# Sums of later log gates in each prefix block: seven small matmuls on TensorE, or a row through memory and VectorE

## Chip, cores and metric

The kernel runs on the 8 cores of one Trainium2 chip. Every core computes its own 256 of the 2048 prompt positions, one decode sample and one copy of the shared memory keys; no core talks to another. The metric is the device time of the slowest core in microseconds.

## What is computed

The reference is one step of a hybrid decoder trunk: short gated convolution and mLSTM, memory cross-attention, SwiGLU, each with an RMS norm. What matters here is the mLSTM state that each chunk hands on, with `lf` the log of the forget gate and `ig` the input gate:

```python
b = jnp.cumsum(lf, axis=-1)
b_last = b[..., -1]
a = b_last[..., None] - b + ig            # log weight of each position in the new state
m_new = jnp.maximum(b_last + m, jnp.max(a, axis=-1))
decay = jnp.exp(b_last + m - m_new)
s = jnp.exp(a - m_new[..., None])
C_new = decay[..., None, None] * C + jnp.einsum('bhs,bhsv,bhsd->bhvd', s, v, k)
n_new = decay[..., None] * n + jnp.einsum('bhs,bhsd->bhd', s, k)
```

`b_last - b` at a position is the sum of `lf` over all later positions of its chunk. The kernel takes 256 positions as one chunk, two tiles of 128 positions (TT = 2) by 4 heads, so a block has 8 columns of 128 log gates, and for each column it needs the sums over later rows.

## The kernel before

Each core first rebuilds the state in front of its own positions from the blocks of 256 positions that come before it: seven prefix blocks c = 0 to 6 (NPRE = 7), the same seven steps on every core, with blocks that don't exist masked by columns of constants (C_VALID, C_NEG). Then it works on its own block (gates, q, k, v, the heads, attention, the feed-forward layers).

A prefix block on TensorE is six groups (ORDER, two token tiles by three column groups of 336 or 352), each of 24 matmuls: 8 slices k of the input by three products of high and low halves (L594 to L596). Four PSUM banks go round among the groups. VectorE's kv_out(c, i) empties the bank of group i (L1434, and for groups 0 and 1 also the gate columns into `gts`, L1431 and L1433), and TensorE takes a bank again when it is empty. The inputs of the next block are split by ScalarE (x_high, L1041) and VectorE (x_low, L1416): slices 0 to 3 of block c+1 early in block c, slices 4 to 7 when group 5 of block c has freed their slots.

The recurrence of a block runs beside that. ScalarE makes softplus of the gates (block_soft, L1069 to L1073); VectorE makes `lf` (log_forget, L1443 and L1445); TensorE multiplies the 128x128 triangle `later` with the 128x8 `lf` into a side bank (chain_sums, L608); VectorE adds the input gates and the totals to it and takes a maximum (weights_log, L1451 to L1458); GpSimd reduces over partitions (block_total, L510; block_top, L515); VectorE makes the exponents (L1465 to L1470), ScalarE exp (block_exp, L1077), VectorE the weighted values `sv` (weighted, L1480 and L1481), TensorE the outer products into two side banks (outer, L616), and VectorE the new state (new_states, L1487).

The order on each engine is written out by hand. On TensorE a table `steps` says at which half group of which block chain_sums(b) and outer(b) stand: place (c, 2i+1) is after slice 3 of group i, (c, 2i+2) after the group. On VectorE the loop over c lists kv_out, exponents, weighted, log_forget, new_states, weights_log and x_low in order; block 1 has an order of its own. On ScalarE each block is x_high of slices 0 to 3, block_exp(c-1), block_soft(c), x_high of slices 4 to 7, then the squares of the next tokens (tok_squares, block_r). In block 2 both engines also split the first pieces of the later weights (high and low, L1011 and L1392), in block 3 they add squares of the core's own tokens (own_square, own_add), in block 6 they normalise these (own_high, L1102; own_scale, L1516 and L1521), and the first unit behind the blocks, the gates, waits for the last of them.

SP issues nearly all loads, in one written order; ScalarE's own queue carries only `rows_d`/`rows_b` (the same way through memory, in the later heads) and half of the last store.

Of the kernel before, what the change touches and what calls it, by code (L numbers as in the profile page):

```python
# [13 lines left out]
F32 = mybir.dt.float32  # L14
F32R = mybir.dt.float32r
ALU = mybir.AluOpType
# [126 lines left out]
def trunk(nc, x_pre, x_tok, x_own, mem_x, mem_tok, w_kv, w_st, head0, head1, head2, head3, mats_d, kvb_d, st_conv, st_c, st_n, st_m, kc_d, vc_d,  # L143
          y, o_fin, o_mk, o_mv):
    with ExitStack() as ctx:
        def tensor(where, name, shape, dt=F32):
            return where.enter_context(nc.sbuf_tensor(name, shape, dt))

        def sems(names):
            return [ctx.enter_context(nc.semaphore(n)) for n in names.split()]  # L150
# [3 lines left out]


        rows_d = nc.dram_tensor("rows_d", (1, HEADS * OWN), F32, kind="Internal").ap()
        cst = tensor(ctx, "cst", [P, NCST])
        mats = tensor(ctx, "mats", [P, 4 * P + HEADS * HEADS])
        ident, ones, later, maskneg = (mats[:, i * P:(i + 1) * P] for i in range(4))
# [11 lines left out]
        state = fin[:, 0:F_C].rearrange("p (h d) -> p h d", h=HEADS)  # L171
        c_dec = fin[:, F_C:F_N].rearrange("p (h d) -> p h d", h=HEADS)
        n_dec = fin[:, F_N:F_PCONV]
        small = tensor(ctx, "small", [P, 264])


        with ExitStack() as one:
# [74 lines left out]
        mrows = mrows_all[0:HEADS]  # L252
        xt = tensor(ctx, "xt", [P, 2, WH])
        sq = tensor(ctx, "sq", [P, 512])

        cursor = [0]

        def cut(n):
            cursor[0] += n
            return small[:, cursor[0] - n:cursor[0]]  # L260
# [1 line left out]
        r_col = cut(2 * TT).rearrange("p (b t) -> p b t", b=2)  # L262
        r_ln = cut(2 * TT).rearrange("p (b t) -> p b t", b=2)
        tok_ss = cut((NPRE + 1) * TT).rearrange("p (b t) -> p b t", t=TT)
        gts = cut(TT * 8).rearrange("p (t g) -> p t g", t=TT)
        soft = cut(TT * HEADS).rearrange("p (t h) -> p t h", t=TT)
        lf = cut(TT * HEADS).rearrange("p (t h) -> p t h", t=TT)
        lw = cut(TT * HEADS).rearrange("p (t h) -> p t h", t=TT)
        pm = cut(HEADS)
        top = cut(2 * HEADS).rearrange("p (b h) -> p b h", b=2)  # L270
        total = cut(2 * TT * HEADS).rearrange("p (b c) -> p b c", b=2)
# [32 lines left out]
            "w_hi_done w_lo_done wg_hi_done wg_lo_done xp_hi_done xp_lo_done tok_squared xp_used")  # L304
        tok_first = ring("tok_first", TT)
        tok_loaded = ring("tok_loaded", 2)
        kv_done, kv_evac, mem_diag, r_done, gates_in, soft_done, lf_done, suf_done, pm_done = sems(
            "kv_done kv_evac mem_diag r_done gates_in soft_done lf_done suf_done pm_done")
        top_done, total_done, ex_pre, ex_done, sv_done, outer_done, state_done = sems(
            "top_done total_done ex_pre ex_done sv_done outer_done state_done")  # L310
        set_up, v_step, a_step, p_step = sems("set_up v_step a_step p_step")
# [21 lines left out]
        def col(c):  # L333
            return cst[:, c:c + 1]

        def after(eng, s, n):
            if n > 0:
                eng.wait_ge(s, n)
# [240 lines left out]
        def _(pe):  # L579
# [19 lines left out]
                elif i == NG - 1:  # L599
                    mm.then_inc(xp_used, 1)  # L600

            def chain_sums(b):

                if b == 0:
                    pe.wait_ge(mats_loaded, 16)
                pe.wait_ge(lf_done, b + 1)
                both = lf.rearrange("p t h -> p (t h)")
                pe.matmul(b5[:, 0:8], later, both, start=True, stop=True).then_inc(suf_done, 1)  # L608

            def outer(b):  # L610

                pe.wait_ge(sv_done, b + 1)
# [48 lines left out]

            steps = {}
            for b in range(NPRE):
                places = [(1, 5), (1, 11)] if b == 0 else [(1, 12), (2, 7)] if b == 1 else [(b, 7), (b + 1, 5)]
                for place, step in zip(places, (chain_sums, outer)):
                    steps.setdefault(place, []).append((step, b))
            for c in range(1, NPRE):
                for i in range(NG):

# [317 lines left out]
        def _(act):  # L987
# [78 lines left out]
            def block_soft(c):  # L1066

                act.wait_ge(gates_in, TT * c + TT)
                st(act.activation(soft, gts[:, :, HEADS:2 * HEADS], ACT.Abs))  # L1069
                st.settle()  # L1070
                st(act.activation(soft, soft, ACT.Exp, scale=-1.0))
                st.settle()
                act.activation(soft, soft, ACT.Ln, bias=1.0).then_inc(soft_done, 1)  # L1073

            def block_exp(b):
                act.wait_ge(ex_pre, b + 1)
# [303 lines left out]
        def _(v):  # L1380
# [38 lines left out]
            def kv_out(c, i):  # L1419

                t, (c0, c1, c2) = ORDER[i][0], GROUPS[ORDER[i][1]]
                v.wait_ge(kv_done, NG * c + i + 1)
                if i == 0:
                    v.wait_ge(r_done, c + 1)
                    if c == 0:
                        v.wait_ge(kvb_loaded, 16)
                    after(v, outer_done, c - 1)
                bank, r = kv_bank(c, i), r_col[:, c % 2, t:t + 1]
                if c1 > c2:
                    high, low = (bank[:, c2 - c0 + j * 2 * HEADS:c2 - c0 + (j + 1) * 2 * HEADS] for j in range(2))  # L1430
                    st(v.scalar_tensor_tensor(out=gts[:, t], in0=high, scalar=r, in1=cst[:, C_GB:C_GB + 2 * HEADS], op0=ALU.mult, op1=ALU.add))  # L1431
                    st.settle()
                    v.scalar_tensor_tensor(out=gts[:, t], in0=low, scalar=r, in1=gts[:, t], op0=ALU.mult, op1=ALU.add).then_inc(gates_in, 1)  # L1433
                v.scalar_tensor_tensor(out=kvp[:, c % 2, t, c0:c2], in0=bank[:, 0:c2 - c0], scalar=r,  # L1434
                                       in1=kv_bias[:, c0:c2], op0=ALU.mult, op1=ALU.add).then_inc(kv_evac, 1)

            def log_forget(c):

                v.wait_ge(soft_done, c + 1)
                v.wait_ge(gates_in, TT * c + TT)  # L1440
                after(v, suf_done, c)
                after(v, total_done, c)
                st(v.scalar_tensor_tensor(out=lf, in0=gts[:, :, HEADS:2 * HEADS], scalar=0.0, in1=soft, op0=ALU.min, op1=ALU.subtract))  # L1443
                st.settle()
                v.tensor_scalar(lf, lf, col(C_VALID + c), None, ALU.mult).then_inc(lf_done, 1)  # L1445

            def weights_log(b):

                v.wait_ge(suf_done, b + 1)
                after(v, top_done, b)  # L1450
                st(v.scalar_tensor_tensor(out=lw, in0=b5[:, 0:8].rearrange("p (t h) -> p t h", t=TT), scalar=col(C_NEG + b), in1=gts[:, :, 0:HEADS],  # L1451
                                          op0=ALU.add, op1=ALU.add))
                st.settle()

                v.wait_ge(total_done, b + 1)
                st(v.tensor_tensor(lw[:, 0], lw[:, 0], total[:, b % 2, HEADS:2 * HEADS], ALU.add))
                st.settle()
                v.tensor_tensor(pm, lw[:, 0], lw[:, 1], ALU.max).then_inc(pm_done, 1)  # L1458
# [71 lines left out]
            for c in range(1, NPRE):  # L1530
                def extra(i):
                    if c == 2:
                        lows(i + 1)
                    elif c == NPRE - 1:
                        if i == 0:
                            v.wait_ge(tok_squared, NPRE + 1)
                        own_scale(2 * i)
                        own_scale(2 * i + 1)
                        if i == 3:
                            own_scale(KT)  # L1540

                if c == 1:
                    weights_log(0)
                for k in range(4):
                    x_low(c + 1, k)
                    if c == OWN_SUM - 1:
                        own_add(k)
                if c == 1:
                    kv_out(c, 0)
                    kv_out(c, 1)  # L1550
                    exponents(0)
                    weighted(0)
                    log_forget(c)
                    kv_out(c, 2)
                    new_states(0)
                    kv_out(c, 3)
                    weights_log(c)
                    kv_out(c, 4)
                else:
                    exponents(c - 1)  # L1560
                    kv_out(c, 0)
                    weighted(c - 1)
                    kv_out(c, 1)
                    extra(0)
                    log_forget(c)
                    new_states(c - 1)
                    extra(1)
                    kv_out(c, 2)
                    extra(2)
                    weights_log(c)  # L1570
                    kv_out(c, 3)
                    kv_out(c, 4)
                for k in range(4, KT):
                    x_low(c + 1, k)
                    if c == OWN_SUM - 1:
                        own_add(k)
                extra(3)
                kv_out(c, 5)

            def unit(kind, m):  # L1580
                u = AT[kind, m]
# [491 lines left out]
```

## Time and profile before

| | |
|---|---|
| median of 3 runs | 615.44 us (615.17 to 680.39) |
| profiled execution | 614.99 us, of which 613.2 us are the span of its slowest core |
| spans of the 8 cores | 611.5 to 613.2 us |
| TensorE busy | 602.2 us, 98% of the span |
| VectorE busy | 367.4 us, 60% |
| ScalarE busy | 282.2 us, 46% |
| GpSimd busy | 149.4 us, 24% |
| moved by DMA | 97.88 MB, 160 GB/s on average |

A matmul's duration in the records runs to its modelled end, and the next one starts before that; the distance of two starts says what one costs. Times in the rows are microseconds from the start of the span on the slowest core.

### The profile page before, as it was taken

The numbers are of one execution on the slowest core, as the hardware profiler recorded it, in microseconds if no ns is written. First come the engines' busy times: TensorE is split into PE (matmuls) and PEld (weight loads), VectorE is DVE, ScalarE is ACT, GpSimd is POOL, SyncE is SP. The second block draws the span as 40 slices with busy tenths as digits, with TensorE's granted clock in tenths as the row PEclk, the third lists the DMA queues.
The fourth block names the chain that finished last, engine by engine and source line by source line (L and its number), as shares of the span: only waits on it lengthen the run. The fifth ranks groups of instructions, "written<-read, shape, count | busy, mean of one in ns | idle before, by whom it ended". The sixth has DMA issues, their size and how long they took to land.

```text
span 613.2 us, 11250 instructions; the slowest of 8 cores (611.5 to 613.2 us)
## 1 busy us (share of the span) xinstructions
PE 602.2 (98%) x4540; PEld 593.2 (97%) x4540; DVE 367.4 (60%) x703; ACT 282.2 (46%) x525; POOL 149.4 (24%) x140
## 2 busy tenths in 40 slices
PE   8999999999999999999999999999999999999994
PEld 7999999999999999999999977999999999999994
DVE  4655674553668048877687866586555555565551
ACT  5734253241545135655465554356445445453451
POOL 0000000100001020101279400283434434333330
PEclk8999999999999999999999999999999999999998
DMA  8996263431003215544795943285655555556632
GB/s 257 284 337 218 87 187 132 138 86 54 1 1 104 70 21 168 168 152 146 205 298 173 268 144 137 70 240 174 199 179 176 192 183 175 188 192 204 206 105 69
DMA packets 26228, 97.88 MB, mean 160 GB/s; under 512 B 3516, under 2 KB 3648, under 8 KB 24640
## 3 DMA queue, kind: packets, MB, share of 16 engines
q1 hardware_dynamic: 25736, 96.10, 49.7%
q10 hardware_dynamic: 440, 1.06, 0.6%
q8 instruction: 36, 0.59, 0.4%
q14 instruction: 16, 0.13, 0.1%
HBM read 93.45 MB, written 3.70 MB: 158 GB/s over the span
## 4 chain that ended last, share of the span: by engine, by line
PE 97%; DMA 1%; DVE 1%; ACT 0%; issue 0%; DVEq 0%; SPq 0%
PE gb L582 63%; PE gb L594 8%; PE gb L595 8%; PE gb L596 8%; PE side L616 2%; PE side L919 1%; PE gb L635 1%; PE side L582 1%; DMA kvp<-head 1%; PE side L594 0%; PE side L595 0%; PE side L596 0%; PE side L635 0%; DVE gained L1929 0%; PE side L823 0%; PE side L899 0%
## 5 line engine op out<-in xcount | busy, mean ns | idle before, releaser
L1011 ACT ACTIVATE w_hi<-w_raw 128x1024 fp32r<-128x1024 f32 x129 | 136.0, 1057 | 103.8 <-PE gb L582 98.3
L1392 DVE TENSOR_TENSOR w_lo<-w_raw,w_hi 128x1024 fp32r<-128x1024 f32 x128 | 166.4, 1306 | 11.9 <-ACT w_hi L1011 11.5
L582 PE MATMUL gb<-xn_hi,w_hi 128*128 128x258 f32 (+1 forms) x584 | 165.9, 285 | 0.0
L582 PE MATMUL gb<-xn_lo,w_hi 128*128 128x258 f32 (+1 forms) x584 | 164.0, 281 | 0.0
L582 PE MATMUL gb<-xn_hi,w_lo 128*128 128x258 f32 (+1 forms) x576 | 163.6, 284 | 0.0
L582 PEld LDWEIGHTS gb<-xn_lo,w_hi 128*128 128x128 f32 x584 | 110.2, 189 | 0.1
L582 PEld LDWEIGHTS gb<-xn_hi,w_hi 128*128 128x128 f32 x584 | 109.8, 188 | 0.1
L582 PEld LDWEIGHTS gb<-xn_hi,w_lo 128*128 128x128 f32 x576 | 108.4, 188 | 0.0
L594 PE MATMUL gb<-wkv_hi,xp_hi 128*128 128x352 f32 (+1 forms) x300 | 97.1, 324 | 0.0
L595 PE MATMUL gb<-wkv_hi,xp_lo 128*128 128x352 f32 (+1 forms) x300 | 96.1, 320 | 0.0
L596 PE MATMUL gb<-wkv_lo,xp_hi 128*128 128x352 f32 (+1 forms) x300 | 95.5, 318 | 0.0
L594 PEld LDWEIGHTS gb<-wkv_hi,xp_hi 128*128 128x128 f32 x300 | 56.4, 188 | 0.0
L595 PEld LDWEIGHTS gb<-wkv_hi,xp_lo 128*128 128x128 f32 x300 | 56.4, 188 | 0.0
L596 PEld LDWEIGHTS gb<-wkv_lo,xp_hi 128*128 128x128 f32 x300 | 56.4, 188 | 0.0
L1041 ACT ACTIVATE xp_hi<-x_raw,cst 128x256 fp32r<-128x256 f32 x61 | 28.1, 501 | 58.9 <-PE gb L596 57.8
L572 POOL TENSOR_TENSOR hid<-gate,up 128x258 f32<-128x258 f32 x22 | 36.0, 1634 | 63.7 <-DVE up L1913 55.1
L582 PE MATMUL gb<-h_hi,w_hi 128*128 128x258 f32 x176 | 49.9, 284 | 0.0
L582 PE MATMUL gb<-h_hi,w_lo 128*128 128x258 f32 x176 | 49.7, 283 | 0.0
L582 PE MATMUL gb<-h_lo,w_hi 128*128 128x258 f32 x176 | 49.7, 282 | 0.0
L582 PE MATMUL gb<-act_hi,w_hi 128*128 128x258 f32 x128 | 36.6, 286 | 0.0
L582 PE MATMUL gb<-act_hi,w_lo 128*128 128x258 f32 x128 | 36.2, 283 | 0.0
L582 PE MATMUL gb<-act_lo,w_hi 128*128 128x258 f32 x128 | 36.2, 283 | 0.0
(310 smaller groups left out, 1076.0 us busy)
## 6 DMA issues: line engine op xcount, KB each, us to landing
w_raw<-w_st SPq DMA_DIRECT2D x129, 512.0 KB, 4.6
x_raw<-x_pre SPq DMA_DIRECT2D x13, 512.0 KB, 9.4
tok<-x_tok SPq DMA_DIRECT2D x6, 1024.0 KB, 12.5
w_raw<-w_kv SPq DMA_DIRECT2D x5, 512.0 KB, 12.0
kvp<-head SPq DMA_DIRECT2D x2, 640.0 KB, 8.2
x<-x_own SPq DMA_DIRECT2D x1, 1040.0 KB, 15.9
tok<-x_tok SPq DMA_DIRECT2D x2, 512.0 KB, 10.6
tok<-mem_tok SPq DMA_DIRECT2D x1, 1024.0 KB, 6.9
```

Source lines behind the costliest of these rows:

```text
L572: pool.tensor_tensor(hid[:, f % 2, :], gate[:, f % 2, :], up[:, f % 2, :], ALU.mult).then_inc(hid_done, 1)
L582: mm = pe.matmul(out, a, b, start=first and i == 0, stop=last and i == len(pairs) - 1)
L594: pe.matmul(bank[:, 0:c1 - c0], hi, wkv_hi[:, k, c0:c1], start=k == 0, stop=False)
L595: pe.matmul(bank[:, 0:c1 - c0], lo, wkv_hi[:, k, c0:c1], start=False, stop=False)
L596: mm = pe.matmul(bank[:, 0:c2 - c0], hi, wkv_lo[:, k, c0:c2], start=False, stop=k == KT - 1)
L616: mm = pe.matmul(st_banks[h // 2][:, h % 2 * V1:h % 2 * V1 + V1], kvp[:, b % 2, t, h * P:(h + 1) * P], sv[:, t, h, :], start=t == 0, stop= ...
L635: mm = pe.matmul(kv_bank(0, i)[:, 0:n], x_tile(0, k, t)[x_part], w[:, k, c0:c0 + n], start=k == 0 and not low and x_part == 0, stop=False)
L919: mm = pe.matmul(bank[:, 0:OWN], mem_v[:, mt, k * P:(k + 1) * P], probt[:, h, mt, 0:OWN], start=mt == 0, stop=mt == MT - 1)
L1011: act.activation(w_hi[:, r % NS, :], w_raw[:, i % NR, :], ACT.Copy).then_inc(w_hi_done, 1)
L1041: act.activation(xp_hi[:, slot_x(i), :], x_raw[:, j % XH, k % 4, :], ACT.Copy, scale=col(gain + k)).then_inc(xp_hi_done, 1)
L1392: v.tensor_tensor(w_lo[:, r % NS, :], w_raw[:, i % NR, :], w_hi[:, r % NS, :].bitcast(F32), ALU.subtract).then_inc(w_lo_done, 1)
```

## The change

The triangle product leaves TensorE. ScalarE, after block_soft(c), waits for `lf`, writes its 128x8 values to an internal tensor in memory, waits until they have landed, and reads them back as one row of 1024 values that goes to all 128 partitions (`lf_row`). VectorE, in weights_log, waits for that row, multiplies it in place with the triangle (seen by columns, so the inner step is 8 values), reduces along the positions into `suffix`, and goes on as before. The constant triangle is turned over, `gts` has two buffers, and the order changes: on TensorE outer(0) goes from half of group 5 of block 1 to its end, outer(1) from half of group 3 of block 2 to half of group 4; on VectorE weights_log(0) goes from the start of block 1 to behind kv_out(1, 1), new_states(0) and weights_log(1) to the end of block 1, and in later blocks weights_log(c) goes from before kv_out(c, 3) to behind it.

```diff
+        lf_d = nc.dram_tensor("lf_d", (2, P * TT * HEADS), F32, kind="Internal").ap()
+        lf_row = tensor(ctx, "lf_row", [P, P * TT * HEADS])
-            def chain_sums(b):
-                if b == 0:
-                    pe.wait_ge(mats_loaded, 16)
-                pe.wait_ge(lf_done, b + 1)
-                both = lf.rearrange("p t h -> p (t h)")
-                pe.matmul(b5[:, 0:8], later, both, start=True, stop=True).then_inc(suf_done, 1)
...
-                places = [(1, 5), (1, 11)] if b == 0 else [(1, 12), (2, 7)] if b == 1 else [(b, 7), (b + 1, 5)]
-                for place, step in zip(places, (chain_sums, outer)):
-                    steps.setdefault(place, []).append((step, b))
+                steps.setdefault((1, 12) if b == 0 else (2, 9) if b == 1 else (b + 1, 5), []).append((outer, b))
...
                 act.activation(soft, soft, ACT.Ln, bias=1.0).then_inc(soft_done, 1)
+                act.wait_ge(lf_done, c + 1)
+                act.dma_start(lf_d[c % 2:c % 2 + 1].rearrange("o (p c) -> (o p) c", p=P), lf.rearrange("p t h -> p (t h)")).then_inc(lf_out, 16)
+                act.wait_ge(lf_out, 16 * (c + 1))
+                after(act, suf_done, c)
+                act.dma_start(lf_row[:], lf_d[c % 2:c % 2 + 1].to_broadcast([P, P * TT * HEADS])).then_inc(lf_in, 16)
...
             def weights_log(b):
+                if b == 0:
+                    v.wait_ge(mats_loaded, 16)
+                v.wait_ge(lf_in, 16 * (b + 1))
+                cells = lf_row.rearrange("p (l c) -> p c l", c=TT * HEADS)
+                st(v.tensor_tensor(cells, cells, later.rearrange("p (o l) -> p o l", o=1).to_broadcast([P, TT * HEADS, P]), ALU.mult))
+                st.settle()
+                v.tensor_reduce(suffix, cells, AX.X, ALU.add).then_inc(suf_done, 1)
                 v.wait_ge(suf_done, b + 1)
...
-                if c == 1:
-                    weights_log(0)
                 for k in range(4):
                     x_low(c + 1, k)
...
                     kv_out(c, 1)
+                    weights_log(0)
+                    kv_out(c, 2)
                     exponents(0)
                     weighted(0)
                     log_forget(c)
-                    kv_out(c, 2)
-                    new_states(0)
                     kv_out(c, 3)
-                    weights_log(c)
                     kv_out(c, 4)
...
                     extra(2)
+                    kv_out(c, 3)
                     weights_log(c)
-                    kv_out(c, 3)
                     kv_out(c, 4)
...
                 kv_out(c, 5)
+                if c == 1:
+                    new_states(0)
+                    weights_log(1)
```

## Rows read from the trace of the kernel before

**Rows 1.** Page, part 4: shares of the chain that ended last, by engine.
```profile
PE 97%; DMA 1%; DVE 1%; ACT 0%; issue 0%; DVEq 0%; SPq 0%
```
**Rows 2.** Waits of TensorE: who for whom, us in total, times, longest.
```profile
PE gb L635 <- ACT wkv_hi L998: 1.0, 1, 1.0
...
```
**Rows 3.** Timeline of TensorE in block 4: start, us, engine, line, operation.
```profile
120.48 0.32 PE L596 MATMUL gb<-wkv_lo,xp_hi 128*128 128x352 f32 x1
120.64 0.28 PE L608 MATMUL side<-small,mats 128*128 128x8 f32 x2
...
121.03 0.32 PE L595 MATMUL gb<-wkv_hi,xp_lo 128*128 128x352 f32 x1
```
**Rows 4.** Groups by line and form: operation, shapes, count, busy us, mean ns, idle before.
```profile
L1410 DVE TENSOR_TENSOR wkv_lo<-w_raw,wkv_hi 128x1024 fp32r<-128x1024 f32 x5 | 6.1, 1223 | 1.9 <-ACT wkv_hi L1004 1.9
...
L1809 DVE TENSOR_REDUCE small<-side 128x2 f32<-128x512 f32 x4 | 2.7, 684 | 3.6 <-PE side L582 3.6
...
L572 POOL TENSOR_TENSOR hid<-gate,up 128x258 f32<-128x258 f32 x22 | 36.0, 1634 | 63.7 <-DVE up L1913 55.1
```
**Rows 5.** DMA issues of the whole run: queue, count, KB each, median us to landing.
```profile
y<-gained ACTq DMA_DIRECT2D x2, 258.0 KB, 4.1
...
rows_b<-rows_d ACTq DMA_DIRECT2D x1, 512.0 KB, 4.6
```
**Rows 6.** DMA issues between 30 and 60 us.
```profile
x_raw<-x_pre SPq DMA_DIRECT2D x3, 512.0 KB, 10.4
```
**Rows 7.** Timeline of VectorE around block 1.
```profile
35.52 0.23 DVE L1445 TENSOR_SCALAR small<-small,cst 128x8 f32<-128x8 f32 x1
...
41.54 1.67 DVE L1416 SCALAR_TENSOR_TENSOR xp_lo<-x_raw,cst,xp_hi 128x256 fp32r<-128x256 f32 x4
...
44.83 0.35 DVE L1465 TENSOR_TENSOR small<-small 128x4 f32<-128x4 f32 x2
...
47.41 0.23 DVE L1445 TENSOR_SCALAR small<-small,cst 128x8 f32<-128x8 f32 x1
```
**Rows 8.** Timeline of ScalarE at the start of block 1.
```profile
35.09 1.06 ACT L1051 ACTIVATE tok<-tok 128x1024 f32<-128x1024 f32 x1 [1.39 <-DMA tok<-x_tok]
...
37.76 1.70 ACT L1041 ACTIVATE xp_hi<-x_raw,cst 128x256 fp32r<-128x256 f32 x4
```
**Rows 9.** Timeline of VectorE in blocks 2 and 3.
```profile
71.45 1.13 DVE L1487 SCALAR_TENSOR_TENSOR fin<-fin,small,side 128x129 f32<-128x129 f32 x4 [5.51 <-PE side L616]
...
75.26 0.22 DVE L1451 SCALAR_TENSOR_TENSOR small<-side,cst,small 128x8 f32<-128x8 f32 x1
...
75.79 0.57 DVE L1434 SCALAR_TENSOR_TENSOR kvp<-gb,small,kv_bias 128x352 f32<-128x352 f32 x1
...
89.71 0.17 DVE L1481 COPY sv<-small 128x8 f32<-128x8 f32 x1
```
**Rows 10.** Timeline of TensorE: starts of blocks 2 and 3, outer products 1 and 2.
```profile
56.32 0.40 PE L594 MATMUL gb<-wkv_hi,xp_hi 128*128 128x336 f32 x1
...
69.47 1.95 PE L616 MATMUL side<-sv,kvp 128*128 128x129 f32 x16
...
81.11 0.32 PE L594 MATMUL gb<-wkv_hi,xp_hi 128*128 128x336 f32 x1
...
90.31 1.95 PE L616 MATMUL side<-sv,kvp 128*128 128x129 f32 x16
92.02 0.41 PE L594 MATMUL gb<-wkv_hi,xp_hi 128*128 128x352 f32 x1
```
**Rows 11.** Timelines of VectorE, and of TensorE, at the end of block 6.
```profile
166.79 0.23 DVE L1445 TENSOR_SCALAR small<-small,cst 128x8 f32<-128x8 f32 x1
...
179.14 0.48 DVE L1516 SCALAR_TENSOR_TENSOR xt<-x,cst,r_row 128x260 f32<-128x260 f32 x1
...
181.07 0.43 DVE L1521 TENSOR_TENSOR xn_lo<-xt,xn_hi 128x260 fp32r<-128x260 f32 x1
...
181.56 0.39 PE L582 MATMUL gb<-xn_hi,w_hi 128*128 128x258 f32 x1
```

More of the change, by code:

```diff
@@ L173, in trunk @@
         n_dec = fin[:, F_N:F_PCONV]
-        small = tensor(ctx, "small", [P, 264])
+        small = tensor(ctx, "small", [P, 288])
         with ExitStack() as one:
@@ L264, in trunk @@
         tok_ss = cut((NPRE + 1) * TT).rearrange("p (b t) -> p b t", t=TT)
-        gts = cut(TT * 8).rearrange("p (t g) -> p t g", t=TT)
+        gts_both = cut(2 * TT * 8).rearrange("p (b t g) -> p b t g", b=2, t=TT)
         soft = cut(TT * HEADS).rearrange("p (t h) -> p t h", t=TT)
@@ L268, in trunk @@
         lw = cut(TT * HEADS).rearrange("p (t h) -> p t h", t=TT)
+        suffix = cut(TT * HEADS)
         pm = cut(HEADS)
@@ L306, in trunk @@
         tok_loaded = ring("tok_loaded", 2)
-        kv_done, kv_evac, mem_diag, r_done, gates_in, soft_done, lf_done, suf_done, pm_done = sems(
-            "kv_done kv_evac mem_diag r_done gates_in soft_done lf_done suf_done pm_done")
+        kv_done, kv_evac, mem_diag, r_done, gates_in, soft_done, lf_done, suf_done, pm_done, lf_out, lf_in = sems(
+            "kv_done kv_evac mem_diag r_done gates_in soft_done lf_done suf_done pm_done lf_out lf_in")
         top_done, total_done, ex_pre, ex_done, sv_done, outer_done, state_done = sems(
@@ L1068, in block_soft @@
                 act.wait_ge(gates_in, TT * c + TT)
-                st(act.activation(soft, gts[:, :, HEADS:2 * HEADS], ACT.Abs))
+                st(act.activation(soft, gts_both[:, c % 2, :, HEADS:2 * HEADS], ACT.Abs))
                 st.settle()
@@ L1430, in kv_out @@
                     high, low = (bank[:, c2 - c0 + j * 2 * HEADS:c2 - c0 + (j + 1) * 2 * HEADS] for j in range(2))
-                    st(v.scalar_tensor_tensor(out=gts[:, t], in0=high, scalar=r, in1=cst[:, C_GB:C_GB + 2 * HEADS], op0=ALU.mult, op1=ALU.add))
+                    st(v.scalar_tensor_tensor(out=gts_both[:, c % 2, t], in0=high, scalar=r, in1=cst[:, C_GB:C_GB + 2 * HEADS], op0=ALU.mult, op1=ALU.add))
                     st.settle()
-                    v.scalar_tensor_tensor(out=gts[:, t], in0=low, scalar=r, in1=gts[:, t], op0=ALU.mult, op1=ALU.add).then_inc(gates_in, 1)
+                    v.scalar_tensor_tensor(out=gts_both[:, c % 2, t], in0=low, scalar=r, in1=gts_both[:, c % 2, t], op0=ALU.mult, op1=ALU.add).then_inc(gates_in, 1)
                 v.scalar_tensor_tensor(out=kvp[:, c % 2, t, c0:c2], in0=bank[:, 0:c2 - c0], scalar=r,
@@ L1440, in log_forget @@
                 v.wait_ge(gates_in, TT * c + TT)
-                after(v, suf_done, c)
+                after(v, lf_out, 16 * c)
                 after(v, total_done, c)
-                st(v.scalar_tensor_tensor(out=lf, in0=gts[:, :, HEADS:2 * HEADS], scalar=0.0, in1=soft, op0=ALU.min, op1=ALU.subtract))
+                st(v.scalar_tensor_tensor(out=lf, in0=gts_both[:, c % 2, :, HEADS:2 * HEADS], scalar=0.0, in1=soft, op0=ALU.min, op1=ALU.subtract))
                 st.settle()
@@ L1447, in weights_log @@
             def weights_log(b):
+                if b == 0:
[5 more added lines that the diff above has]
+                v.tensor_reduce(suffix, cells, AX.X, ALU.add).then_inc(suf_done, 1)
                 v.wait_ge(suf_done, b + 1)
                 after(v, top_done, b)
-                st(v.scalar_tensor_tensor(out=lw, in0=b5[:, 0:8].rearrange("p (t h) -> p t h", t=TT), scalar=col(C_NEG + b), in1=gts[:, :, 0:HEADS],
+                st(v.scalar_tensor_tensor(out=lw, in0=suffix.rearrange("p (t h) -> p t h", t=TT), scalar=col(C_NEG + b), in1=gts_both[:, b % 2, :, 0:HEADS],
                                           op0=ALU.add, op1=ALU.add))
@@ L2004 @@
     mats[:, P:2 * P] = 1
-    mats[:, 2 * P:3 * P] = idx[:, None] > idx[None, :]
+    mats[:, 2 * P:3 * P] = idx[:, None] < idx[None, :]
     mats[:, 3 * P:4 * P] = np.where(idx[:, None] > idx[None, :], MASKED, 0)
```

## Prediction

> **What bounds the kernel now.** I read the chain of work that ended last first: 97% of it is TensorE [rows 1]. The waits of TensorE come next: the longest is 1.0 us, at L635 in the first block, and none of the six comes from the blocks that the change touches [rows 2]. So TensorE sets the end, and a microsecond on VectorE, ScalarE or a DMA queue costs nothing unless it makes TensorE wait. Last I read the timelines of blocks 1 to 3 and of the hand-over to the gates, to see how early each operand of TensorE is there. "Group i" below is one turn of the loop over ORDER, k a slice of it, O the end of an outer product on TensorE.
>
> **What is taken away.** A product is two matmuls at L608. Matmuls follow each other 0.16 us apart, so the second one behind 120.48 should start at 120.80; it starts at 121.03 [rows 3]. A product costs 0.23 us, seven cost 1.6 us. That is all that TensorE can gain.
>
> **What is added on VectorE.** Each weights_log gets a multiply of 128x1024 elements and a reduce of as many. A multiply-like TENSOR_TENSOR of that size takes 1.22 us; a reduce of 512 takes 0.68, so twice as many about 1.22 at the same rate [rows 4]. Neither row has the access pattern of the change: its inner loop steps 32 bytes. No row here does, so the price is open. From below it is 1.22 each (nothing is excluded, since each element must pass); from above I take the slowest elementwise row, GpSimd's 6.3 ns per element (1634 ns for 258), which would make 6.5 us each [rows 4]. I take 1.22, the row of the same engine, form and size, and 2.5 us for the pair with a short gap. With the three small additions (0.53 us, from 75.26 to 75.79 [rows 9]) a weights_log takes 3.0 us.
>
> **What is added on the queues.** ScalarE issues a write of 4 KB, waits for its landing, then issues a read of 512 KB. The read is the same kind as the rows_b transfer, which lands 4.6 us after its issue; the nearest write from ScalarE's queue is y, 258 KB in 4.1 us [rows 5]. I take 3.6 for the write with the wake-ups around it (from below nothing, from above 10.4, what an SP transfer takes from 30 to 60 us [rows 6]). So the row is there 8.2 us after log_forget, and ScalarE stands still for 3.6 us. Behind its wait are tok_squares(1) and the first high parts of block 2 in block 0, x_high(c+1, 4 to 7) in block 1, high(1) in block 2, own_high(2) in block 6. Behind VectorE's wait for the row are kv_out, which frees banks, and x_low, which TensorE needs at once. SP's own queue gets no new instruction, GpSimd's none either; GpSimd only gets pm later, and an all-reduce fits behind the kv_out that follows.
>
> **Block 1.** log_forget(0) ends at 35.75 [rows 7], the write has landed at 39.35. tok_squares(1) to x_high(2,0) took 2.67 us from 35.09 to 37.76 [rows 8], so x_high starts at 42.0 and the first tile is there at 42.5. Four x_low (1.67) and two kv_out (about 1.7, up to 44.83 [rows 7]) bring VectorE to 45.9; the row has landed at 43.95, so nothing waits for it. weights_log(0) ends at 48.9, kv_out(1,2) at 49.4. From exponents to the end of log_forget took 2.81 us, from 44.83 to 47.64 [rows 7]: sv is ready at 51.9, log_forget(1) is through at 52.2. x_low(2,4) needs another 3.6 on ScalarE's wait and 1.1 for x_high and itself: 56.9. TensorE wants sv after group 5. Block 2 started at 56.32 with two products ahead of it in block 1, so it now starts at 55.87; an outer product takes 1.7 us of TensorE (90.31 to 92.02 [rows 10]), so group 5 ends at 54.17. Slice 4 comes twelve matmuls into block 2, 0.16 us apart and a little less at 336 columns than at 352, 1.82 us: 57.69. All is in time, by 2.3 and 0.8 us: no stall.
>
> **Blocks 2 and 3.** Here the change moves the outer product of block 1 from group 3 to group 4 (69.47 was its start [rows 10]). After its end O TensorE still has half of group 4 and group 5, 36 matmuls or 5.8 us, then slice 4 of block 3 comes at O+7.6. VectorE starts new_states(1) only then (71.45, O+0.28 [rows 9]). From there to weights_log it took 3.81 us (71.45 to 75.26 [rows 9]: four states, two w_lo, a kv_out), so O+4.1; kv_out(2,3) to O+4.6, weights_log(2) 3.0 to O+7.6, kv_out(2,4) 0.5, x_low(3,4) 0.5: O+8.6. Late by 1.0 us. Behind it, as the 21 rows from 75.79 to 89.71 [rows 9] have them without their idle time: the other x_low (1.2), low(3) (1.1), kv_out(2,5) (0.5), four x_low with own_add (2.6), exponents (0.75), kv_out(3,0) (0.85), weighted (1.4): sv(2) at O+17.0. Before, it was ready at 89.88 and wanted at 90.31, 9.20 us into block 3 [rows 9, 10]. Now it is wanted at O+5.8+9.2+1.0 = O+16.0: late by 1.0 more. Blocks 3 to 5 have the room: in them kv_out(c,4) waits for its group anyway, and the row may be 11 us late. Together 2.0 us; from below nothing if wake-ups overlap better, from above 3.
>
> **Hand-over to the gates.** log_forget(6) ends at 167.0 [rows 11], the row lands at 175.2, and VectorE is free for it by then. weights_log(6) ends at 178.2, kv_out(6,4) at 178.7, four x_low at 180.3, and the last three own_scale take 2.4 us more (179.14 to 181.50): 182.7 in place of 181.5. TensorE took the last slice of the gates at 181.56, at once [rows 11], so this costs 1.2 us (0 if the row lands 1.5 us sooner, 2.5 if later by as much).
>
> **Sum.** -1.6 + 0 + 2.0 + 1.2 = +1.6 us on the profiled execution's 614.99, of which 613.2 are its span. The median of the three runs is 615.44, 0.07% above, so I forecast **617.0 us**, and 613.5 to 621 for this case alone.
>
> **Rivals.**
> 1. *The stride halves VectorE's rate.* If every element of the 32-byte step costs two of the row's element times, the pair takes 4.6 us, 2.1 more. Block 1: x_low(2,4) at 59.0, 1.3 late. Blocks 2 and 3: 2.1 for weights_log(2), and log_forget(2) comes 2.9 later, so that high(1) leaves ScalarE 2.0 after VectorE wants it: 6.1 with the 2.0 of before. Gates: 3.3. Sum -1.6+1.3+6.1+3.3 = +9.1: **624.5**. For it: no strided row shows the full rate. Against it: every contiguous VectorE row does run at one rate. The Trainium skill, "Advanced Engine Details and Errata", section SBUF Cachelines, says that consecutive accesses should fall into the same 16-byte line at least twice, or a penalty is paid; a 32-byte step never does. It gives this rival its weight; no run here shows it yet.
> 2. *The stride costs more than that: slower.* Four places pay each further microsecond of the pair (block 1, weights_log(2), log_forget(2), gates). From 5.3 us for the pair the sum is over 12.3 us, 2%; at three element times (7.3 us) it is +20, **636**. For and against as above; GpSimd's row shows that such a rate exists on this chip, on another engine.
> 3. *The row comes late in the first block.* From 31 to 56 us SP's loads keep the DMA engines full, and a 512 KB transfer takes 10.4 us [rows 6]. If both transfers take that, the row lands at 56.7, sv(0) is ready at 62.7 instead of by 54.17 (8.5 late) and x_low(2,4) is 1.5 late: **627**. Against it: another queue need not stand behind SP's.
> 4. *All is hidden.* Only the products go: 615.4 - 1.6 = **613.8**. Against it speaks the order after O, where VectorE is busy throughout.
>
> **Chances.** Forecast 0.44, rival 1 0.26, rival 2 0.12, rival 3 0.10, rival 4 0.08. About 2% is what a measurement of this kernel can tell from no change. Over 2% slower: rival 2, a fifth of rival 1 and four tenths of rival 3, 0.21. Over 2% faster: 0.01, since the products give 0.26% at most. Within: 0.78. The range goes from rival 4, 613.5, to 628, which takes in rivals 1 and 3; rival 2 and some of 1 and 3, under 0.2, stay outside.
>
> **What would show it.** In the profile after: no L608 group; two VectorE groups of 128x1024 seven times, at 1.2 us each (rival 1: 2.3); the read landing in about 4.6 us; TensorE waiting for xp_lo at the start of block 3, for sv in its group 2, and for xn_lo in the gates, about 1 us each, and nowhere else. A wait for sv in block 1 would be rival 3. The forecast is wrong if the strided pair is not near 2.5 us, or if a wait of TensorE turns up between blocks 4 and 6.

## The result and the profile after

The kernel after takes **645.03 us** (median, 644.72 to 651.36), the kernel before beside it 615.6: ratio 1.0482, 95% interval 1.0463 to 1.0501. The change makes the kernel 4.8% slower. The forecast was 617.0 us, with a range of 613.5 to 628 and a chance of 0.21 for over 2% slower. Ratios, unlike medians, leave out executions in which a whole die (four cores) ran at a lower clock.

The spans of the cores after (core, us, mean granted clock); before they were 611.5 to 613.2 us:

```profile
core 0: 632.2 us, clock 0.986
...
core 5: 627.1 us, clock 0.988
core 6: 643.2 us, clock 0.943
core 7: 642.6 us, clock 0.940
```

So there are two losses: 15 to 22 us on cores 0 to 5, and some 10 more on cores 6 and 7, which have a lower clock. The two lines of the page's part 4, the chain that ended last on core 6, in answer to [rows 1]:

```profile
PE 83%; DMA 9%; DVE 6%; SPq 1%; issue 1%; ACT 0%; DVEq 0%; POOL 0%
PE gb L585 60%; PE gb L597 5%; PE gb L598 5%; PE gb L599 5%; DMA lf_d<-small 3%; DMA lf_row<-lf_d 2%; PE side L611 2%; DMA kv_bias<-kvb_d 2%; DMA x_raw<-x_pre 2%; PE side L912 1%; DVE lf_row L1452 1%; DVE small L1454 1%; DVE kvp L1433 1%; PE side L585 1%; DVE w_lo L1391 1%
```

TensorE was 97% of the chain and is now 83%; both new transfers are on it. The waits of TensorE on core 0 (whom it waited for: us in total, times, longest), where [rows 2] had nothing from these blocks:

```profile
PE side L611 <- DVE sv L1487: 7.6, 2, 7.0
PE gb L597 <- DVE xp_lo L1415: 5.4, 2, 2.8
PE gb L597 <- DVE kvp L1433: 2.5, 1, 2.5
...
PE gb L585 <- DVE xn_lo L1527: 1.0, 2, 0.6
```

These four are 16.5 us. Core 0 became 632.2 - 612.8 = 19.4 us longer and has lost 1.6 us of products; 19.4 + 1.6 - 16.5 = 4.5 us are left, which I put down to the clock behind the waits. That share is a remainder and was not measured alone: the rows of core 0 show 5.2 us of work at 0.50 up to 68 us, an estimated 2.6 us of it (from:to, length, TensorE busy and matmuls, granted clock, DMA share, GB/s).

```profile
60.00:68.00 8.00, 5.20 (x22) 0.50 0.25 51
```

Where the large waits stand on core 0, timeline of TensorE (start, us, what; in brackets the idle time before and what ended it):

```profile
51.71 0.43 PE L597 MATMUL gb<-wkv_hi,xp_hi 128*128 128x352 f32 x1 [2.45 <-DVE kvp L1433]
62.80 3.81 PE L611 MATMUL side<-sv,kvp 128*128 128x129 f32 x16 [6.99 <-DVE sv L1487]
96.44 0.42 PE L597 MATMUL gb<-wkv_hi,xp_hi 128*128 128x336 f32 x1 [2.84 <-DVE xp_lo L1415]
```

The first is group 5 of block 1, the second outer(0), the third slice 4 of block 3. Why outer(0) is late: the timeline of ScalarE on core 6 in blocks 0 and 1, then that of VectorE.

```profile
36.49 0.34 ACTq L1069 DMA_DIRECT2D lf_d<-small  x1
44.62 0.33 ACTq L1072 DMA_DIRECT2D lf_row<-lf_d  x1
45.00 1.06 ACT L1044 ACTIVATE tok<-tok 128x1024 f32<-128x1024 f32 x1 [10.59 <-DMA lf_d<-small]
```

```profile
48.47 1.69 DVE L1415 SCALAR_TENSOR_TENSOR xp_lo<-x_raw,cst,xp_hi 128x256 fp32r<-128x256 f32 x4 [12.01 <-ACT xp_hi L1034]
...
54.65 2.10 DVE L1452 TENSOR_TENSOR lf_row<-lf_row,mats 128x1024 f32<-128x1024 f32 x1 [2.79 <-DMA lf_row<-lf_d]
56.78 2.07 DVE L1454 TENSOR_REDUCE small<-lf_row 128x8 f32<-128x1024 f32 x1
...
61.15 1.29 DVE L1486 TENSOR_TENSOR sv<-kvp,small 128x512 f32<-128x512 f32 x2 [0.28 <-ACT small L1076]
```

The write takes 44.62 - 36.49 = 8.1 us, the read 54.65 - 44.62 = 10.0, multiply and reduce (the pair, from here on) 4.2, and sv(0) is ready at 62.5. The forecast had 51.9. In block 3 it happens again: write issued at 107.09, read at 115.39 (8.3 us), multiply at 120.44. The two groups over all blocks (count, busy us, mean ns), in answer to [rows 4]:

```profile
L1452 DVE TENSOR_TENSOR lf_row<-lf_row,mats 128x1024 f32<-128x1024 f32 x7 | 15.7, 2238 | 10.5 <-DMA lf_row<-lf_d 10.5
...
L1454 DVE TENSOR_REDUCE small<-lf_row 128x8 f32<-128x1024 f32 x7 | 14.9, 2127 | 0.2
```

A pair is 4.4 us, 1.8 times the 2.44 of the contiguous rows. Last the clock of core 6 by stretches:

```profile
64.00:68.00 4.00, 4.00 (x24) 0.72 0.68 134
72.00:100.00 28.00, 26.13 (x152) 0.81 0.22 76
132.00:235.00 103.00, 103.00 (x643) 0.81 0.23 73
235.00:300.00 65.00, 64.63 (x546) 1.00 0.35 111
```

On cores 6 and 7 the granted clock stays near 0.81, between the levels of 1.2 and 2.4 GHz (0.5 and 1.0), until about 235 us; their mean clock is 0.939 to 0.943 in all four executions. On core 5 it is 1.00 from 132 to 235 us, with 738 matmuls in place of 643.

### The profile page after: what moved, and what is told of

Read it like the earlier page. It is cut to its first block, busy times and chain, and to the rows that moved or that the text cites. A ratio compares the mean times of both kernels' runs of the same rounds, so it can differ in the third digit from the quotient of the medians.

```text
span 643.2 us, 11256 instructions; the slowest of 8 cores (627.1 to 643.2 us)
## 1 busy us (share of the span) xinstructions
PE 621.4 (97%) x4526; PEld 610.7 (95%) x4526; DVE 396.3 (62%) x717; ACT 282.5 (44%) x525; POOL 149.0 (23%) x140
## 4 chain that ended last, share of the span: by engine, by line
PE 83%; DMA 9%; DVE 6%; SPq 1%; issue 1%; ACT 0%; DVEq 0%; POOL 0%
PE gb L585 60%; PE gb L597 5%; PE gb L598 5%; PE gb L599 5%; DMA lf_d<-small 3%; DMA lf_row<-lf_d 2%; PE side L611 2%; DMA kv_bias<-kvb_d 2%; DMA x_raw<-x_pre 2%; PE side L912 1%; DVE lf_row L1452 1%; DVE small L1454 1%; DVE kvp L1433 1%; PE side L585 1%; DVE w_lo L1391 1%
## 5 line engine op out<-in xcount | busy, mean ns | idle before, releaser
L597 PE MATMUL gb<-wkv_hi,xp_hi 128*128 128x352 f32 (+1 forms) x300 | 105.3, 351 | 5.7 <-DVE xp_lo L1415 3.2
L598 PE MATMUL gb<-wkv_hi,xp_lo 128*128 128x352 f32 (+1 forms) x300 | 103.8, 346 | 0.0
L599 PE MATMUL gb<-wkv_lo,xp_hi 128*128 128x352 f32 (+1 forms) x300 | 103.0, 343 | 0.0
L597 PEld LDWEIGHTS gb<-wkv_hi,xp_hi 128*128 128x128 f32 x300 | 64.5, 215 | 7.5 <-DVE xp_lo L1415 4.2
L598 PEld LDWEIGHTS gb<-wkv_hi,xp_lo 128*128 128x128 f32 x300 | 64.5, 215 | 0.0
L599 PEld LDWEIGHTS gb<-wkv_lo,xp_hi 128*128 128x128 f32 x300 | 64.4, 215 | 0.0
L1415 DVE SCALAR_TENSOR_TENSOR xp_lo<-x_raw,cst,xp_hi 128x256 fp32r<-128x256 f32 x61 | 26.2, 480 | 19.7 <-ACT xp_hi L1034 19.7
## 6 DMA issues: line engine op xcount, KB each, us to landing
x<-x_own SPq DMA_DIRECT2D x1, 1040.0 KB, 14.8
tok<-x_tok SPq DMA_DIRECT2D x2, 512.0 KB, 10.4
```

The costliest lines, as they stand in the source:

```text
L597: pe.matmul(bank[:, 0:c1 - c0], hi, wkv_hi[:, k, c0:c1], start=k == 0, stop=False)
L598: pe.matmul(bank[:, 0:c1 - c0], lo, wkv_hi[:, k, c0:c1], start=False, stop=False)
L599: mm = pe.matmul(bank[:, 0:c2 - c0], hi, wkv_lo[:, k, c0:c2], start=False, stop=k == KT - 1)
L1415: v.scalar_tensor_tensor(out=xp_lo[:, slot_x(i), :], in0=head_x[i] if i < NHEAD else x_raw[:, i // 4 % XH, k % 4, :], scalar=col(gain + k) ...
```

## The experiments

Theory: three causes act together, the pair's stride (rival 1), the row's lateness behind SP's loads (rival 3), and the clock that follows TensorE's waits. Rivals: the stride alone is the loss (rival 2's size), the transfers alone, or ScalarE's standing still behind its wait. Ratios are to the kernel before.

**The stride alone, and the full queue alone (e1, e2, e3).** e1 lets the pair go over contiguous elements (it then sums other positions):

```diff
-                cells = lf_row.rearrange("p (l c) -> p c l", c=TT * HEADS)
+                cells = lf_row.rearrange("p (c l) -> p c l", c=TT * HEADS)
```

e2 holds two of SP's loads until the row is there; e3 does both:

```diff
+            sp.wait_ge(lf_in, 16)
             sp.dma_start(x[:], x_own).then_inc(own_loaded, 16)
...
+            sp.wait_ge(lf_in, 16 * 4)
             tokens_for(4)
```

> The multiply and the reduce of the row go over it in the order in which it lies, so neither steps 32 bytes; the sums are then those of other positions, which leaves the result wrong and the work the same. Theory (stride, late row and clock together): each of the two takes 1.2 us in place of 2.2, the row still lands at about 54 us, so that the outer product of block 0 is still late by 3 us or more and the clock still falls behind it; 632 to 639. Rival A (the stride alone is the cause): 617 to 620. Rival B (the late row in block 0 alone): 640 or more, as the pair is not on the path.

> SP holds its loads twice: from the own tokens on until the row of block 0 has landed, and from the tokens of block 4 on until the row of block 3 has landed. Theory: the write of block 0 lands in 1.4 to 3.5 us in place of 8 to 10 and the read in 4 to 5 in place of 10, so TensorE waits no more than 2 us for sv in block 1; the strided pair still delays blocks 2 and 3 by 3 to 6 us; 622 to 630. Rival A (the stride alone): 640 or more. Rival B (the late row alone): 615 to 618. If the held loads are late themselves, TensorE waits for xp_lo in blocks 2 to 5 instead.

> The two edits together (again with the sums of other positions). Theory: the sum of the forecast, 615 to 620, with waits of TensorE of 1 us at most and the clock at full speed from block 1 on. If something else costs time as well (the waits of ScalarE, the order), 622 or more.

Measured: e1 627.09 us (1.0176, 1.0154 to 1.0198), e2 629.17 (1.0217, 1.0187 to 1.0248), e3 623.70 (1.0127, 1.0101 to 1.0154). In e1 the pair is 1219 + 1220 ns, the transfers are as late as before (write 37.48 to 45.62 us), and no core shows the stretch at 0.81. In e2 block 0's write takes 2.2 us in place of 8.1 (38.03 to 40.24), but the held loads now lie before block 1's write, which takes 7.2 (55.95 to 63.19). Neither cause alone is the loss, and the write's length follows what SP has in flight. Two of my bands were missed: e1 lies 5 us under the theory's 632, and e3 lies above the theory's 620, so the two edits do not take all of the loss away; e3 still waits 7.0 us for xp_lo (core 2).

**Without the row's way (e4, e5).** No transfers and no waits for them; the row is set to zero once, so all sums are zero. e5 has the contiguous pair as well.

```diff
-                act.wait_ge(lf_done, c + 1)
-                act.dma_start(lf_d[c % 2:c % 2 + 1]...).then_inc(lf_out, 16)
-                act.wait_ge(lf_out, 16 * (c + 1))
-                after(act, suf_done, c)
-                act.dma_start(lf_row[:], ...).then_inc(lf_in, 16)
...
-                v.wait_ge(lf_in, 16 * (b + 1))
```

> No write, no read and no wait for them: VectorE multiplies and reduces a row of zeros with the strided pattern, so all sums are zero; the order of the change stays. Theory: what is left is the strided pair, 4.5 us per block, and the order: 620 to 627, no late sv in block 1. Rival (the way through memory costs nothing and VectorE's work all): 640 or more.

> Neither the way through memory nor the stride: VectorE goes over a row of zeros as it lies (so all sums are zero); the order of the change stays. Theory: the working of the forecast without its queue terms, products gone (-1.6), about 1 us late at the start of block 3, nothing at the gates: 613.5 to 616. If the two causes simply add up, this lies 18 us below the run without the way through memory, near 600, which the products cannot give: so the stride must cost less here than with the way through memory, some 2 to 4 us.

Measured: e4 617.65 us (1.0035, 1.0024 to 1.0046), e5 614.55 (0.9976, 0.9967 to 0.9986). Waits of TensorE, e4, then e5:

```profile
PE gb L597 <- DVE xp_lo L1410: 2.8, 1, 2.8
```

```profile
PE gb L597 <- DVE xp_lo L1410: 0.8, 1, 0.8
PE side L611 <- DVE sv L1480: 0.7, 1, 0.7
```

The four kernels make a table: contiguous 614.55 without the way and 627.09 with it, strided 617.65 and 645.03. The way costs 12.5 us contiguous and 27.4 strided; the stride 3.1 without the way and 17.9 with it. The causes do not add, they sharpen each other: together they cost 14.8 us more than their sum. Some 10 us of that is the clock of cores 6 and 7 (next experiment), which no other corner of the table shows; for the rest, the theory is that without the way there is slack that takes the longer pair up. (e4 came 2 us under the band of the theory, e5 inside it.)

**The clock (e6).** The kernel after with 5 small products of the identity before group 5 of block 1, 18 before outer(0), and 5 before slice 4 of blocks 3 and 4, into a side bank that is overwritten later.

```diff
+            def fill(n):
+                for _ in range(n):
+                    pe.matmul(b5[:, 0:P], ident, ident, start=True, stop=True)
```

> The changed kernel, with products of the identity by itself put into a side bank that nothing reads where TensorE waits: 5 before group 5 of block 1, 18 before the outer product of block 0, 5 each before slice 4 of blocks 3 and 4. They cannot bring an operand sooner. Theory (part of the loss is the clock that falls after the waits): the granted clock stays at full speed from 50 to 70 us and the long stretch at 0.81 on cores 6 and 7 goes, 628 to 637. Rival (the waits alone are the loss, the clock a symptom): the same time as the changed kernel, 643 to 647, or more by what the products take.

Measured: 634.49 us (1.0291, 1.0272 to 1.0309), spans of 627.9 to 632.7 us. Core 7 in the stretch from 132 to 235 us, after and then e6:

```profile
132.00:235.00 103.00, 103.00 (x643) 0.81 0.23 72
```

```profile
132.00:235.00 103.00, 101.85 (x723) 1.00 0.23 78
```

Work was only added, and 10.5 us came back: the clock of cores 6 and 7 was that much of the loss. The others' spans are about as they were, since the row is as late as before. The filling is no sure cure: in one of e6's four executions cores 6 and 7 took 642.2 and 642.7 us at a mean clock of 0.947 (644.46 us in all), as in the kernel after.

**Where the queue is full, the row is late (e7).** SP's loads are held so that the rows of blocks 0 and 1 come first:

```diff
-            sp.dma_start(x[:], x_own).then_inc(own_loaded, 16)
+            sp.wait_ge(lf_in, 16)
             tokens_for(2)
+            half(6)
+            sp.wait_ge(lf_in, 32)
             for r in range(NR):
                 piece(r)
-            half(6)
             half(7)
+            sp.dma_start(x[:], x_own).then_inc(own_loaded, 16)
             tokens_for(3)
```

(and the second hold of e2.)

> Loads in another order and held: tokens of block 2 and inputs of block 3 go once the row of block 0 has landed, weights, own tokens and the rest once the row of block 1 has landed, the tokens of block 4 and on once that of block 3 has. Theory: all three rows land in 3.5 to 5 us, nothing is late in blocks 1 and 2, what is left is the strided pair and the order as in the run without the way through memory: 618 to 621. Rival (the way through memory costs by ScalarE's standing still even when quick): 624 or more. The held loads may be late in block 2 (w_hi, xp_hi), which TensorE's waits would show.

Measured: 626.11 us (1.0175, 1.0154 to 1.0195). Writes and reads on ScalarE's queue:

```profile
37.21 0.34 ACTq L1072 DMA_DIRECT2D lf_d<-small  x1
39.78 0.33 ACTq L1075 DMA_DIRECT2D lf_row<-lf_d  x1
...
55.47 0.33 ACTq L1072 DMA_DIRECT2D lf_d<-small  x1
56.88 0.33 ACTq L1075 DMA_DIRECT2D lf_row<-lf_d  x1
...
72.99 0.33 ACTq L1072 DMA_DIRECT2D lf_d<-small  x1
82.41 0.33 ACTq L1075 DMA_DIRECT2D lf_row<-lf_d  x1
```

Blocks 0 and 1 now take 2.6 and 1.4 us and TensorE of core 0 waits in neither block 1 nor 2; the jam has moved to block 2 (9.4 us), and with it the waits: 4.0 us for kvp and 3.5 for xp_lo in block 3. So 626.11 lies over the theory's 621, in the rival's band of 624 or more. The rival's mechanism is there too, though not with a quick trip: VectorE waits in block 2 for the w_hi that ScalarE has behind its wait, and not for the row.

```profile
83.87 1.23 DVE L1394 TENSOR_TENSOR w_lo<-w_raw,w_hi 128x1024 fp32r<-128x1024 f32 x1 [6.81 <-ACT w_hi L1007]
```

**ScalarE's standing still (e8 to e15).** e8 is the kernel before with the change's write, wait and read on ScalarE; nobody waits for the row.

> The kernel before with its products and its order, and ScalarE's write, wait and read added, with nobody waiting for the row. Theory: the write of block 0 lands 8 us after its issue, ScalarE is late with tok_squares(1) and r, so that kv_out(1, 0) and (1, 1) free their banks late for group 5 of block 1, and the first low parts of block 2 follow late; later blocks have room: 617 to 621. Rival (only VectorE's wait for the row hurts): 615 to 616.

Measured: 621.72 us (1.0095, 1.0079 to 1.0111), 5.9 above the kernel before and just over the 621 expected. ScalarE stands still for 11.0 us in block 0 and 9.1 in block 1, and TensorE waits for kvp in block 1, 3.3 us. So the trip has a price by ScalarE's wait, where no row is waited for. Does it add to the row's lateness in the kernel after? e9 lets GpSimd issue both transfers (strided pair), e10 is e9 with the contiguous pair:

```diff
             def block_total(b):
                 pool.wait_ge(lf_done, b + 1)
+                pool.dma_start(lf_d[...], lf...).then_inc(lf_out, 16)
...
             def block_top(b):
+                pool.wait_ge(lf_out, 16 * (b + 1))
+                after(pool, suf_done, b)
+                pool.dma_start(lf_row[:], ...).then_inc(lf_in, 16)
```

> GpSimd issues the write, waits for it and issues the read, in place of ScalarE; the strided pair stays, every sum is made. ScalarE then never stands still. Theory A (the row's lateness and ScalarE's standing still each cost time of their own; the latter cost 5.9 us in the kernel before with the trip added, e8): the wait of TensorE for kvp in block 1 (2.1 us) goes, the waits for xp_lo shrink, the wait for sv in block 1 stays at 4 to 7 us: 637 to 641. Theory B (ScalarE's share is hidden behind VectorE's lateness): 643 to 646, with the waits of TensorE as in the kernel after. If GpSimd's queue carries small transfers more slowly than ScalarE's (no row of GpSimd's queue exists so far), the write takes over 10 us and the time is above 646.

> e9 with the pair on contiguous elements (the sums are then of other positions). Theory A: 6 us under e1's 627.1, 620 to 623. Theory B: 626 to 628.

Measured: e9 641.03 us (1.0425, 1.0392 to 1.0458), e10 631.37 (1.0264, 1.0249 to 1.0279). Neither decides, for GpSimd itself stood still in block 0 of e9, for nothing that the profile shows:

```profile
39.24 0.86 POOL L512 DMA_DIRECT2D lf_d<-small  x1 [37.65 <-DVE small L1443]
54.83 0.43 POOL L514 PARTITION_ALL_REDUCE small<-small  x1 [14.73 <-issue]
55.13 0.74 POOL L519 DMA_DIRECT2D lf_row<-lf_d  x1
```

e13 and e14 are e9 and e10 with one all-reduce of zeros at GpSimd's start, which takes that stall into the idle time of the beginning:

> e9 with one small all-reduce of zeros at GpSimd's start. In e9 GpSimd stood 14.7 us between the first write and the first all-reduce, waiting for nothing that the profile shows; if that is a one-time start of its all-reduce, it now falls into the idle time at the beginning, and the first read is issued when the write has landed. Theory A (ScalarE's standing still costs time of its own): no wait for kvp in block 1, the wait for sv in block 1 back at 4 to 7 us, 635 to 640. Theory B (only the row's lateness counts): 643 to 646. If the 14.7 us stays: 641 as e9.

> e13 with the pair on contiguous elements (sums of other positions). Theory A: 6 us under e1's 627.1, 620 to 623. Theory B: 626 to 628.

Measured: e13 637.32 us (1.0353, 1.0319 to 1.0386), e14 629.12 (1.0208, 1.0185 to 1.0230). e13's median lies in theory A's band, but not for A's reason. The band was reckoned from 645, which has the 10 us of cores 6 and 7; e13 has no such stretch, and against e6 (634.5) nothing is won. e14 is 2.0 us above e1, where A wanted 6 under. TensorE of e13, core 7:

```profile
62.83 3.81 PE L618 MATMUL side<-sv,kvp 128*128 128x129 f32 x16 [9.15 <-DVE sv L1489]
```

outer(0) starts at 62.8, as after. TensorE no longer waits for kvp there, but so much longer for sv: the row sets that time, and in block 1 ScalarE's standing still lies in its shadow. That is theory B's mechanism, but its bands (643 to 646, 626 to 628) were missed as well, and e13 is no clean test: its row of block 2 lands 7.9 us after the read's issue (89.32 to 97.21), and TensorE then waits 9.0 us for xp_lo at the start of block 3, against 2.8 on core 0 after. The cleaner pair is e14 and e1, where nothing was won. In block 2 of e7 the standing still did cost.

Three runs halve the stride's price with every sum made: the multiply goes over the row in its own order, and only the reduce steps 32 bytes (1.22 + 2.13 to 2.16 us).

```diff
-                st(v.tensor_tensor(cells, cells, later.rearrange("p (o l) -> p o l", o=1)..., ALU.mult))
+                flat = lf_row.rearrange("p (l c) -> p l c", c=TT * HEADS)
+                st(v.tensor_tensor(flat, flat, later.rearrange("p (l o) -> p l o", o=1)..., ALU.mult))
```

> e9, but the multiply goes over the row in its own order with the triangle's row held for 8 values; only the reduce steps 32 bytes. All sums are made. Multiply 1.2 us, reduce 2.1, pair 3.4 in place of 4.4. Theory A: half way between e9 and e10, 628 to 632. Theory B: half way between the kernel after and e1, 635 to 638. It is the best whole version so far if A holds, but still over the kernel before, 615.4, since no more than 1.6 us can be won by the products.

> The kernel after with that same multiply in the row's own order, ScalarE issuing the trip. If the loss grows evenly with the pair's length: half way between e1 (627.1) and the kernel after (645.0), 635 to 637, clocks between. If the 10 us of cores 6 and 7 come and go with the length of TensorE's wait in block 1 as a step: either under 632 with no stretch at 0.81, or over 640 with it.

> e13 with the multiply in the row's own order (pair 3.4 us), every sum made. Theory A: 624 to 629. Theory B: 630, as e12's undisturbed profile.

Measured: e11 (on e9) 634.96 us (1.0318, 1.0302 to 1.0333), e15 (on e13) 634.01 (1.0290, 1.0236 to 1.0345). e11 lies at the edge of theory B's 635 to 638; e15 is over both bands (624 to 629, 630). In e12 (ScalarE issues) two executions count, 629.9 and 630.4, the first with 1.00 on cores 6 and 7 from 132 to 235 us, where the kernel after has 0.81. One microsecond less in the pair brings some 15 us back, most of it the clock: a step, as expected of the clock theory. With two executions there is no interval.

**All causes lessened at once, with every sum made (e16, e17).** e16 is e15 with e7's holds. e17 holds x_own and the half behind it once more, until block 2's row is there:

```diff
+            sp.wait_ge(lf_in, 48)
             sp.dma_start(x[:], x_own).then_inc(own_loaded, 16)
```

> e15 with e7's holds on SP's loads, every sum made. All three causes that can be lessened without leaving work out are: ScalarE's standing still, half of the stride's price, the full queue in blocks 0 and 1. If they are the causes: 619 to 624, with no wait of TensorE in block 1 and the jam at block 2's trip no longer reaching ScalarE's w_hi. If the held loads are themselves too late: 626 or more. Not under 615.4.

> e16 with x_own and the half behind it held until the row of block 2 has landed too, so that the trips of blocks 0 to 3 all meet a queue with little in flight. In e16 the one long wait of TensorE left (5 to 11 us for xp_lo at the start of block 3) stands behind block 2's write, which took 8.3 us with 5 MB of loads in flight. If that write is the whole cause, it takes under 3 us, the wait shrinks to 1 to 2 us (the pair at 3.4 us still costs one), and the time is 617.5 to 620. If the held loads bring a wait of their own (own squares in block 3, tokens of block 3), 622 or more.

Measured: e16 625.33 us (1.0158, 1.0114 to 1.0203), e17 **617.48** (1.0046, 1.0030 to 1.0062). e16 is 1.3 us over its band of 619 to 624. Block 2's write and read on GpSimd's queue and the long wait of TensorE that follows, e16 (core 3) and then e17 (core 2):

```profile
70.96 0.58 POOL L518 DMA_DIRECT2D lf_d<-small  x1 [5.92 <-DVE small L1449]
...
80.18 0.56 POOL L525 DMA_DIRECT2D lf_row<-lf_d  x1 [8.26 <-DMA lf_d<-small]
...
92.83 0.65 PE L607 MATMUL gb<-wkv_hi,xp_hi 128*128 128x336 f32 x1 [10.81 <-DVE xp_lo L1420]
```

```profile
70.38 0.58 POOL L519 DMA_DIRECT2D lf_d<-small  x1 [5.92 <-DVE small L1450]
...
75.45 0.56 POOL L526 DMA_DIRECT2D lf_row<-lf_d  x1 [4.09 <-DMA lf_d<-small]
...
85.73 0.65 PE L608 MATMUL gb<-wkv_hi,xp_hi 128*128 128x336 f32 x1 [4.43 <-DVE xp_lo L1421]
```

e17 undoes 27.5 of the 29.4 us. The write still takes 5.1 us and the wait 4.4, more than the 3 and the 1 to 2 expected; that the time came out at the low end of its band all the same is in part luck. No whole version beats the kernel before: only 1.6 us of products could be won, and half the stride remains.

## Why the prediction was wrong

Two rivals, each given a lower chance than the forecast, came true together, and a third effect was in no rival.

- **"I take 3.6 for the write"**, and 4.6 for the read: failed. 8.1 and 10.0 us in block 0, 8.3 for the write of block 3. Both prices are enough where the queues are quiet (in e7 1.4 to 2.6 us for the writes of blocks 0 and 1, and 3.7 for the median read). I had [rows 6], 10.4 us for a transfer in just that stretch, and kept it as a bound because "another queue need not stand behind SP's". It did: e2 and e7 shorten the write by moving SP's loads alone. The Trainium skill, "DMA: Bandwidth & Descriptors", section Queues, rings and completion order, says that each DMA engine takes turns between the queues, a packet at a time. That does not promise a short landing: 4 KB took 8.1 us. In which order the engines took the packets no run here shows.
- **"I take 1.22, the row of the same engine, form and size"**: failed, 2.24 and 2.13 us. e1 shows that the step of 32 bytes is the cause: 1.22 each without it. The Trainium skill, "Advanced Engine Details and Errata", section SBUF Cachelines, was weighed as rival 1; the trace agrees with it. Rival 1's price for the pair, 4.6 us, was 0.2 too high.
- **The rivals.** The price of rival 3 held better than its chance of 0.10. Rival 3 alone said 627; e1, which has its cause and not rival 1's, took 627.1, and TensorE of core 6 waits 7.8 us in block 1 (2.4 for kvp, 5.4 for sv) where rival 3 had 8.5 for sv. Rival 1 said 7.5 us above the forecast; e6 less e1 is 7.4, but that is the stride behind a late row. With no row to wait for, the stride costs 3.1 (e4 less e5), so rival 1's own case, a long pair with a prompt row, was probably priced too high and the match is largely chance. The error was to treat them as exclusive: 627 + 7.5 = 634.5 was no case of mine, and e6 stands there.
- **No term for the clock.** The text had the waits, but not what they do to TensorE afterwards: 10.5 us on cores 6 and 7 (e6), and perhaps 4.5 on core 0, of which the rows show 2.6.
- **"Block 1 ... no stall"**: failed, as a result of the write. ScalarE's x_high(2,0), wanted at 42.0, came at 47.9; VectorE came to kv_out(1,1) late, and group 5 found no bank (1.3 to 4.6 us for kvp, by core). I had written down what is queued behind ScalarE's wait, and priced it with 3.6 us.
- **"Blocks 3 to 5 have the room"**: failed for block 3. Its row came 13.4 us after the write was issued, and the start of block 4 waits 1.4 us for xp_lo (core 6). The text took 8.2 us for the row and let it be 11 late; 5.2 us late was enough, so the room was sized too large. It is the late row that takes it: e1, with the short pair, waits 1.1 us there, e4, with the long pair and no trip, not at all.
- **Right:** the order that outer(1)'s move brings. e5, with the pair and the row at the price that I took or better, has the two waits that I put at 1.0 us each, for xp_lo and for sv, at 0.8 and 0.7. The gates wait, forecast at 1.2, was 1.0 and 1.2 us on cores 0 and 1 and 0.4 or less on the others. Products fell away as said: no group of chain_sums is left. e4's 617.65 is close to the forecast, but by another sum: a wait of 2.8 us from the stride and no trip.

## What to carry to other kernels

A small transfer on a queue of its own still lands late while another queue keeps the DMA engines full: price a round trip through memory by the stretch in which it falls, both ways, and look at what is in flight there. Take rivals together as well as one by one where they delay the same operand, since slack is used up only once. A wait of a bound TensorE costs more than its length when the clock falls with it.

## What was not expected of the hardware

- **The 0.81 stretch on two cores.** In the profiled execution of the kernel after, cores 6 and 7 ran at 0.81 up to some 170 us after the last long wait in block 1, the other six at 1.00 from 132 to 235 us, though five of them had the longer wait for sv (5.5 to 7.0 us, and 5.0 on core 6). In e9 TensorE of core 0 waited 15.6 us at this place, and every core had 1.00 from 132 to 235 us. So the wait's length does not decide it alone; filling it made the stretch go in three of e6's four executions, and none of e1's four or of e12's two that count has it. Why these two cores, and whether something besides the waits has a part in it, stays open.
- **GpSimd's first all-reduce** stood 14.7 us in e9 behind a transfer's issue. In e13 the one of zeros stood 13.1 us at the start, and block 0's then followed the transfer's issue at once. The Trainium skill, "GPSIMD Engine Reference", section Instruction dispatch, has about 6 us for the first call of a freshly loaded kernel, with no instruction in the profile; these rows show more than twice that, and whether it is the same thing was not tried.
